# Convolution stage of a two-layer hybrid decoder: page lookups placed ahead of the second convolution, sampled units from point 17 of TensorE's stream

## The chip, the cores and the metric

The kernel runs on 1 core of one Trainium2 chip. A core has five engines that run side by side, each with a queue of its own that it works through in order: TensorE (PE in the profile; its weight loads are PEld), VectorE (DVE), ScalarE (ACT), GpSimd (POOL) and SyncE (SP, which only issues transfers). They wait for one another by semaphores. The metric is the device time of one execution in microseconds, as the median of several; lower is better.

## The reference, cut to what matters

One inference step of two layers over two groups: a prompt of 1024 tokens, and 8 sampled sequences of 8 tokens each with 8192 tokens of paged past. Layer 0 is sparse attention: an indexer scores all past keys, each sampled token keeps its best 256, and attends to those alone.

```python
idx, valid = _indexer_topk(iq, iw, ik_all, q_pos, 256)
phys = page_table[pidx // PAGE_SIZE]      # 64 pages of 128 rows per sequence
off = pidx % PAGE_SIZE
k_sel = cache_k[phys, off]; v_sel = cache_v[phys, off]
...
logits = q . k_sel ; p = softmax(logits) ; o = p . v_sel
```

Layer 1 is a gated DeltaNet. Its input projection gives 3072 channels (q, k, v) that go through a causal convolution of four taps over time and a SiLU:

```python
y = sum(xp[:, i:i + T] * w[i] for i in range(4))
return silu(y), xp[:, T:]
```

## The kernel before, in words

The stage in question is `conv_attend` (from L1391). It does two independent things at once: layer 1's projection and convolution for the prompt, and layer 0's attention for the 64 sampled tokens. The prompt's rows of layer 1 are already transposed in `xT`.

**The convolution's stream.** The 3072 channels are cut into 24 chunks (`NCH`) of 128. For a chunk TensorE computes two halves of 512 tokens, each by 8 matrix products over the 1024 inputs (recorded as 16 matmuls), into the two accumulators `acc[:, s, :]`. A half is cut in two, so that the stage has 96 *points* (`POINTS = 4 * NCH`, `at = 4 * c + 2 * s + q`, from L1655 on): a point is 8 recorded matmuls (L1661) and whatever is hung behind it. Before it writes half `s` of chunk `c`, TensorE waits until ScalarE has copied that half of chunk `c - 1` out of the accumulator (`x_ok`).

ScalarE (from L1677) does for each chunk, in this order: `take_half(c, 0)`, the copy of the first half into `xp[:, c % 2]` (L1685), which from chunk 2 on waits for the convolution of chunk `c - 2`; `gate(c - 1)`, the tanh of the chunk before (L1694), which waits for that chunk's convolution; `take_half(c, 1)`. VectorE does `gated_conv(c - 1)` (L1768) and then `conv(c)` (L1758 and three times L1760). SyncE stores the result and loads the weights of three chunks ahead.

**The sampled attention.** Its top 256 of each of two halves of the past are found before the stage. VectorE merges them at the stage's start (`merged()`, L1770 to L1791), then looks the page numbers up in the page table by comparing against each of its entries: `page_rows(u)` does 16 comparisons (L1797) and a reduction (L1799), for u = 0 and 1. `rows()` (L1801 to L1805) turns both into row addresses and signals `phys_ok`. TensorE turns them round (`row_turns()`, L1574) at point `ROWS_AT`. `row_numbers()` on VectorE (L1809) waits for that and writes `rowidx` as integers. Only then can GpSimd start its gathers: one indirect DMA of 128 key rows (`kg`, L1550) or value rows (`vg`, L1557) each, 128 of either kind, keys in a ring of 16 and values in a ring of 32.

`biases()` (L1812 to L1817) makes the masks' inputs, TensorE spreads them at the four points from `MASKS_AT` on (`mask(t)`, L1580 and L1581), and `masks()` on VectorE (L1823, L1824) takes them, waiting for each of the four. `queries()` (L1828, L1831) puts queries and gates into place.

The attention itself is cut into 186 *units* (`NU`). Unit j turns the keys of gather j + 1 (L1590, written to `tpk`), forms the dot products of gather j (L1601, it needs ScalarE's copy of the keys into `ktg`, L1708), and from unit 58 on weighs the values of gather j - 58 (L1632). So units 0 to 57 are key work alone, 58 to 127 are mixed, 128 to 185 are value work alone. Logits, exponentials and probabilities of the four groups of 16 tokens are hung behind fixed units. The units are spread evenly over the points `FIRST` to `LAST - 1`:

```python
n = LAST - FIRST
return range(NU * (k - FIRST) // n, NU * (k + 1 - FIRST) // n)
```

Before, `FIRST = 27` and `LAST = 92`: 65 points, of which 56 have three units and 9 have two. ScalarE and VectorE go through the same points in the same order, so the units' work on them stands at fixed places between their convolution work: on ScalarE the units of a point stand behind whatever of `take_half` and `gate` the point has.

VectorE's order is written out by hand at L1886 to L1911: `merged()`, and then, in each chunk c, the attention work due, `gated_conv(c - 1)`, `conv(c)`, and behind `conv(c)` the extra steps of that chunk. Before: `page_rows(0)` and `queries()` in chunk 0, `page_rows(1)` and `rows()` in chunk 1, `biases()` in chunk 2, `row_numbers()` in chunk 3, `masks()` in chunk 4, `step_sizes()` in chunk 2 and `decays()` in chunk 5 (both for layer 1's gates; ScalarE has its own `decays()` behind `gate(3)`).

Of the kernel before, what the change touches and what calls it, by code (L numbers as in the profile page):

```python
# [1390 lines left out]
def conv_attend(nc, env, between):  # L1391
# [15 lines left out]
    LOGITS, EXPS, PROBS, WEIGH, AHEAD = 2, 10, 20, 26, 12  # L1407
    NU = NK + TU + WEIGH
    POINTS = 4 * NCH
    FIRST = 27  # L1410
    LAST = POINTS - 4
    ROWS_AT, MASKS_AT = 22, 23
    GATES_AT = 4

    def units(k):

        if not FIRST <= k < LAST:
            return range(0)
        n = LAST - FIRST
        return range(NU * (k - FIRST) // n, NU * (k + 1 - FIRST) // n)  # L1420

    point_of = {j: k for k in range(POINTS) for j in units(k)}
    with ExitStack() as ctx:
# [320 lines left out]
        def _(dve):  # L1744
# [4 lines left out]
            def conv(c):  # L1749
                dve.wait_ge(x_ok, 2 * (c + 1))  # L1750
                if c >= YR:
                    dve.wait_ge(st[c % YR], 16 * (c // YR))
                out = y[:, c % YR, :]
                for i in range(4):
                    tap = cw[:, i * NCH + c:i * NCH + c + 1]
                    src = xp[:, c % 2, i:i + SEQ]
                    if i == 0:
                        ins = dve.tensor_scalar(out, src, tap, None, ALU.mult)  # L1758
                    else:
                        ins = dve.scalar_tensor_tensor(out, src, tap, out, ALU.mult, ALU.add)  # L1760
                    if i < 3:
                        link(ins)
                ins.then_inc(conv_ok, 1)

            def gated_conv(c):
                yv = y[:, c % YR, :]
                dve.wait_ge(th_ok, c + 1)
                dve.scalar_tensor_tensor(yv, th[:], 1.0, yv, ALU.add, ALU.mult).then_inc(silu_ok, 1)  # L1768

            def merged():  # L1770
                dve.wait_ge(sel_in, 16 * (3 + 2 * DB))
                link(dve.tensor_copy(idxf[:], top_i[:]))
                link(dve.tensor_scalar(idxf[:], idxf[:], 2.0, off[:], ALU.mult, ALU.add))
                link(dve.tensor_copy(rv[:], top_v[NS:P, ::-1]))
                link(dve.tensor_copy(ri[:], idxf[NS:P, ::-1]))
                link(dve.tensor_tensor(take[:], idxf[0:NS, :], ri[:], ALU.is_lt))
                link(dve.tensor_tensor(key[:], top_v[0:NS, :], rv[:], ALU.is_equal))
                link(dve.tensor_tensor(take[:], take[:], key[:], ALU.mult))
                link(dve.tensor_tensor(key[:], top_v[0:NS, :], rv[:], ALU.is_gt))
                link(dve.tensor_tensor(take[:], take[:], key[:], ALU.max))  # L1780
                link(dve.tensor_tensor(key[:], idxf[0:NS, :], ri[:], ALU.subtract))
                link(dve.tensor_tensor(key[:], key[:], take[:], ALU.mult))
                link(dve.tensor_tensor(key[:], key[:], ri[:], ALU.add))
                link(dve.tensor_copy(keyi[:], key[:]))
                link(dve.tensor_scalar(pgi[:], keyi[:], 7, None, ALU.arith_shift_right))
                link(dve.tensor_scalar(ofi[:], keyi[:], 127, None, ALU.bitwise_and))
                link(dve.tensor_copy(pg[:], pgi[:]))
                dve.tensor_copy(of[:], ofi[:])
                dve.tensor_copy(ptf[:], pti[:])
                dve.tensor_copy(pg2[0:NS, :], pg[:])  # L1790
                link(dve.tensor_scalar(pg2[NS:, :], pg[:], float(-NPG // 2), None, ALU.add))  # L1791

            def page_rows(u):

                for g in range(NPG // 4):
                    n = u * NPG // 4 + g
                    ins = dve.tensor_scalar(found[:, g, :], pg2[:], float(n), ptf[:, n:n + 1], ALU.is_equal, ALU.mult)  # L1797
                link(ins)
                link(dve.tensor_reduce(phys2[:, u, :], found[:].rearrange("p g k -> p k g"), AX.X, ALU.add))  # L1799

            def rows():  # L1801
                link(dve.tensor_tensor(phys2[:, 0, :], phys2[:, 0, :], phys2[:, 1, :], ALU.add))
                link(dve.tensor_copy(phys[:], phys2[NS:, 0, :]))
                link(dve.tensor_tensor(phys[:], phys[:], phys2[0:NS, 0, :], ALU.add))
                dve.scalar_tensor_tensor(phys[:], phys[:], float(PAGE), of[:], ALU.mult, ALU.add).then_inc(phys_ok, 1)  # L1805

            def row_numbers():
                dve.wait_ge(row_t, 1)
                dve.tensor_copy(rowidx[:].rearrange("p a b -> p (a b)"), lgt[:, 0:2 * NS]).then_inc(row_ok, 1)  # L1809

            def biases():
                link(dve.tensor_scalar(bias[:], key[:], float(PAST), -BIG, ALU.is_ge, ALU.mult))  # L1812
                for s in range(DS):
                    ins = dve.tensor_scalar(hit[:, s, :], key[:], float(PAST + s), 0.0, ALU.is_equal, ALU.add, accum_out=sel[:, s:s + 1])
                link(ins)
                for a in range(4):
                    ins = dve.tensor_scalar(selb[:, a, :], sel[:], -1.0, BIG, ALU.add, ALU.mult)  # L1817
                ins.then_inc(mask_ok, 1)

            def masks():  # L1820
                for t in range(NQT):
                    dve.wait_ge(mask_done, t + 1)
                    dve.tensor_copy(mask_s[:, t, :], lgt[:, 0:TOPK])  # L1823
                    dve.tensor_tensor(mask_n[:, t, :], lgt[:, TOPK:TOPK + 32], cmn[:], ALU.add).then_inc(mask_ok, 1)  # L1824

            def queries():
                dve.wait_ge(loads, 64)
                dve.tensor_copy(qTq[:], qs[:].rearrange("p h q -> p q h")).then_inc(qTq_ok, 1)  # L1828
                dve.wait_ge(gT_done, 1)
                for a in range(2):  # L1830
                    ins = dve.tensor_copy(gT[:, 4 * a:4 * a + 4, :].rearrange("p a b -> p (a b)"), tpk[:, a, 0:256])  # L1831
                ins.then_inc(gT_ok, 1)
# [26 lines left out]
            def attend(k0, k1):  # L1859

                for j in range(NU):
                    if not k0 <= point_of[j] < k1:
                        continue
                    for t in range(NQT):
                        b = TU * (t + 1)
                        if j == b + LOGITS:
                            shifted(t)
                        if j == b + EXPS:
                            normed(t)
                        if j == b + PROBS:  # L1870
                            copy_probs(t)
                        if j == b + WEIGH + TU - 1:
                            gated(t)

            def step_sizes():
                link(dve.tensor_tensor(t1[:], ba[:, :, H:], dtb[:].unsqueeze(1).broadcast_to([P, NB, H]), ALU.add))
                dve.scalar_tensor_tensor(t2[:], t1[:], -1.0, t1[:], ALU.mult, ALU.max).then_inc(gb, 1)

            def decays():
                dve.wait_ge(ga, 1)  # L1880
                link(dve.tensor_scalar(beta, beta, 1.0, None, ALU.add))
                link(dve.reciprocal(beta, beta))
                dve.wait_ge(ga, 2)
                link(dve.scalar_tensor_tensor(t1[:], t1[:], 0.0, t2[:], ALU.max, ALU.add))
                dve.scalar_tensor_tensor(g_dec, t1[:], -1.0, al[:].unsqueeze(1).broadcast_to([P, NB, H]), ALU.mult, ALU.mult)
            between(dve, NX - NX_C, NX)  # L1886
            merged()
            for c in range(NCH):
                attend(4 * c, 4 * c + 2)
                if c >= 1:  # L1890
                    gated_conv(c - 1)
                attend(4 * c + 2, 4 * c + 4)
                conv(c)
                if c == 0:
                    page_rows(0)
                    queries()
                if c == 1:
                    page_rows(1)
                    rows()
                if c == 2:  # L1900
                    biases()
                if c == 3:
                    row_numbers()
                if c == 4:
                    masks()
                if c == GATES_AT - 2:
                    step_sizes()
                if c == GATES_AT + 1:
                    decays()
# [1154 lines left out]
```

## Time and profile before

| | us |
|---|---|
| three runs | 2374.79, 2382.32, 2385.66 |
| median | 2382.32 |
| profiled execution, its own time | 2389.49 |
| its span, first to last instruction | 2387.7 |
| TensorE matmuls busy | 2129.1 (89%) |
| VectorE busy | 1410.2 (59%) |
| ScalarE busy | 675.5 (28%) |
| GpSimd busy | 532.8 (22%) |
| mean granted clock of TensorE | 0.932 |
| convolution stage, start of the first and of the last matmul of L1661 | 1231.9 and 1733.8 |

The busy times are shares of the whole span, over stages with different limits. For a change in one stage the timeline of that stage says more: when each engine did what, how long it sat idle before an instruction, and which engine's work released it. The granted clock is the share of full speed (2.4 GHz) that TensorE was given; 0.5 is its lower level (1.2 GHz). Busy matmul time is modelled from pipelined matmuls, so steps of TensorE are measured here from the start of one point to the start of the next.

### The profile page before, as it was taken

What the parts mean: (1) busy time and instruction counts of PE and PEld (TensorE: products, weight loads), DVE (VectorE), ACT (ScalarE), POOL (GpSimd) and SP (SyncE); (2) the same over time, 40 slices, a digit from 0 to 9 for tenths busy, and PEclk for the clock granted to TensorE, in tenths of its full rate; (3) what the DMA queues carried; (4) which work ended last, traced back from release to release, by engine and by line L of the source; (5) the groups of instructions that cost most, each with busy time, mean ns of one, the idle gap of its engine ahead of it and who ended that gap; (6) DMA issues with size and microseconds to landing.
All of it is one profiled execution on the core that took longest, in us unless ns stands there. A gap on an engine that the chain in (4) does not pass through costs nothing. (4 is left out here: it accounts for less than half of the span.)

```text
span 2387.7 us, 25209 instructions
## 1 busy us (share of the span) xinstructions
PE 2129.1 (89%) x9095; PEld 1288.9 (54%) x9095; DVE 1410.2 (59%) x2468; ACT 675.5 (28%) x1683; POOL 532.8 (22%) x534
## 2 busy tenths in 40 slices
PE   6969999799995899997999999999967599999997
PEld 5544553344443556663544556675522487777774
DVE  2368998888786677864767423223313366666662
ACT  2315651111112233322102222221101333444331
POOL 2110210111110000000210567777000312332320
PEclk8779999899997999998999999999989679999998
DMA  4022423010104111003211345445274714223210
GB/s 124 11 73 74 138 71 108 11 44 23 44 22 184 63 45 56 33 9 143 84 53 53 121 125 153 135 135 151 98 252 138 235 37 119 78 62 88 73 43 27
DMA packets 164579, 211.26 MB, mean 88 GB/s; under 512 B 49920, under 2 KB 113720, under 8 KB 164408
## 3 DMA queue, kind: packets, MB, share of 16 engines
q1 hardware_dynamic: 139188, 149.85, 19.7%
q0 software_dynamic: 16896, 50.35, 6.9%
q10 hardware_dynamic: 8372, 9.44, 1.2%
q8 instruction: 74, 1.21, 0.2%
q14 instruction: 49, 0.40, 0.1%
HBM read 164.03 MB, written 45.57 MB: 88 GB/s over the span
## 5 line engine op out<-in xcount | busy, mean ns | idle before, releaser
L1661 PE MATMUL acc_ch<-xnT,w_ch 128*128 128x512 f32 x768 | 358.4, 616 | 0.0
L1661 PEld LDWEIGHTS acc_ch<-xnT,w_ch 128*128 128x128 f32 x768 | 144.7, 196 | 156.5 <-issue 156.2
L780 PE MATMUL acc<-w_qg,xnT 128*128 128x512 f32 (+1 forms) x432 | 198.6, 618 | 0.0
L1550 POOL DMA_INDIRECT kg<-in_cache_k,rowidx x128 | 133.5, 1043 | 141.1 <-DVE rowidx L1809 82.0
L926 DVE MAX8 top_v<-scores 128x8 f32<-128x4100 f32 x32 | 141.7, 4428 | 0.6
L780 PEld LDWEIGHTS acc<-w_qg,xnT 128*128 128x128 f32 (+1 forms) x432 | 82.2, 193 | 110.3 <-issue 110.3
L928 DVE FIND_INDEX8 top_i<-top_v,scores 128x8 uint32<-128x4100 f32 x32 | 141.5, 4422 | 0.0
L930 DVE MATCH_REPLACE8 scores<-top_v,scores 128x4100 f32<-128x4100 f32 x32 | 141.2, 4413 | 0.0
L1557 POOL DMA_INDIRECT vg<-in_cache_v,rowidx x128 | 129.2, 1009 | 39.0 <-issue 34.4
L780 PE MATMUL acc<-w_kvq,xnT 128*128 128x512 f32 (+1 forms) x288 | 130.1, 611 | 3.7 <-PEq L535 3.7
L2622 PE MATMUL PB<-w_out_dn,ogT_dn 128*128 128x512 f32 x288 | 129.5, 604 | 4.0 <-DVE rhs L2886 3.2
L1338 PE MATMUL acc_dn<-w_z,xnT 128*128 128x512 f32 (+1 forms) x384 | 125.3, 483 | 0.2 <-DMA w_z<-in_dn_w_in 0.2
L1091 PE MATMUL ring<-w_out_att,ogT_blk 128*128 128x512 f32 x256 | 111.4, 593 | 0.9 <-ACT ogT_blk L1123 0.9
L111 DVE TENSOR_SCALAR_CACHE_REDUCE junk_topk_s<-key_mask,bs_cand 128x640 f32<-128x640 f32 (+2 forms) x112 | 100.4, 934 | 4.1 <-DMA new_causal<-in_c_new_causal 2.1
L1054 PE MATMUL ring<-kT,q_blk 128*128 128x512 f32 (+3 forms) x192 | 77.7, 517 | 22.7 <-DMA q_blk<-qT_d 17.9
L1685 ACT COPY x_pad<-acc_ch 128x512 f32<-128x512 f32 x48 | 28.1, 585 | 246.2 <-PE acc_ch L1661 246.2
L1338 PEld LDWEIGHTS acc_dn<-w_z,xnT 128*128 128x128 f32 x384 | 63.8, 192 | 62.1 <-issue 61.3
L780 PEld LDWEIGHTS acc<-w_kvq,xnT 128*128 128x128 f32 (+1 forms) x288 | 54.1, 190 | 77.3 <-issue 77.2
L1760 DVE SCALAR_TENSOR_TENSOR y_ch<-x_pad,conv_w,y_ch 128x1024 f32<-128x1024 f32 x72 | 92.5, 1284 | 2.6
L1154 DVE CUSTOM_DVE_ANT_0 lm<-ring,key_mask 128x128 f32<-128x128 f32 (+7 forms) x64 | 48.2, 754 | 76.6 <-PE ring L1054 76.2
L2622 PEld LDWEIGHTS PB<-w_out_dn,ogT_dn 128*128 128x128 f32 x288 | 54.3, 193 | 67.8 <-issue 63.4
L1076 PE MATMUL o_blk<-v_nat,pT_blk 128*128 128x128 f32 x576 | 79.0, 285 | 12.3 <-DVE og_blk L1167 11.6
(395 smaller groups left out, 3794.3 us busy)
## 6 DMA issues: line engine op xcount, KB each, us to landing
w_ch<-in_dn_w_in SPq DMA_DIRECT2D x24, 512.0 KB, 5.0
qkv_d<-y_ch SPq DMA_DIRECT2D x24, 512.0 KB, 5.8
qkv_t<-qkv_d SPq DMA_DIRECT2D x8, 1536.0 KB, 8.1
w_ch_s<-in_dn_w_in SPq DMA_DIRECT2D x5, 2048.0 KB, 8.6
x<-in_x_all SPq DMA_DIRECT2D x9, 512.0 KB, 4.3
gz_t<-z_d SPq DMA_DIRECT2D x9, 512.0 KB, 3.8
y_t<-y_d SPq DMA_DIRECT2D x9, 512.0 KB, 4.6
out_y_all<-y_t SPq DMA_DIRECT2D x9, 512.0 KB, 2.6
```

Of the source, the lines that this page charges most:

```text
L111: ins = dve.tensor_scalar(junk[:, a:a + w], block(i), thr(s), 0.0, op, ALU.add, accum_out=cnt[:, s:s + 1])
L780: ins = pe.matmul(acc[rows(n), k % ACC, :], xnT[:, kk, cols(n)], w[:, kk, :], start=(kk == 0), stop=(kk == KT - 1))
L926: link(dve.max(v, scores[:]))
L928: dve.max_index(top_i[:, 8 * r:8 * r + 8], v, scores[:])
L930: link(dve.match_replace(scores[:], v, scores[:], -3e38))
L1091: ins = pe.matmul(dst[:, a:a + 512], ogT[:, h, :], wo[:, h, a:a + 512], start=(h == 0), stop=(h == H - 1))
L1338: ins = pe.matmul(acc[:, 3 * (n % 2) + c, 0:w], xT[:, k, n * P:(n + 1) * P], wz[:, k, a - CONV:a - CONV + w], start=(k == 0), stop=(k == K ...
L1550: pool.indirect_dma_start(kg[:, j % KR, :], None, ck, bass.IndirectOffsetOnAxis(ap=rowidx[:, u % 2, t * QT + u // 2:t * QT + u // 2 + 1], ...
L1557: pool.indirect_dma_start(vg[:, v % VR, :], None, cv, bass.IndirectOffsetOnAxis(ap=rowidx[:, u % 2, t * QT + u // 2:t * QT + u // 2 + 1], ...
L1661: ins = pe.matmul(acc[:, s, :], w[:, c % WR, k, :], xT[:, k, s * 512:(s + 1) * 512], start=(k == 0), stop=(k == KT - 1))
L1760: ins = dve.scalar_tensor_tensor(out, src, tap, out, ALU.mult, ALU.add)
L2622: ins = pe.matmul(PB[:, c, :], ogT[:, h, :], wo[:, h, r * 512:(r + 1) * 512], start=(h == 0), stop=(h == H - 1))
```

## The change

All is in `conv_attend`. The units begin at point 17 (`FIRST`), so they spread over 75 points: 36 with three units, 39 with two. The rows are turned round at point 12 in place of 22, the masks spread at points 17 to 20 in place of 23 to 26. On VectorE `page_rows(0)` goes ahead of `conv(0)`. Behind `conv(0)` now come `page_rows(1)`, `rows()` and `row_numbers()`, behind `conv(1)` `queries()` and `biases()`, behind `conv(3)` `masks()`. No instruction is added or removed on any engine.

```diff
--- before.py
+++ after.py
@@ -1407,9 +1407,9 @@
     LOGITS, EXPS, PROBS, WEIGH, AHEAD = 2, 10, 20, 26, 12
     NU = NK + TU + WEIGH
     POINTS = 4 * NCH
-    FIRST = 27
+    FIRST = 17
     LAST = POINTS - 4
-    ROWS_AT, MASKS_AT = 22, 23
+    ROWS_AT, MASKS_AT = 12, 17
     GATES_AT = 4
 
     def units(k):
@@ -1885,6 +1885,7 @@
                 dve.scalar_tensor_tensor(g_dec, t1[:], -1.0, al[:].unsqueeze(1).broadcast_to([P, NB, H]), ALU.mult, ALU.mult)
             between(dve, NX - NX_C, NX)
             merged()
+            page_rows(0)
             for c in range(NCH):
                 attend(4 * c, 4 * c + 2)
                 if c >= 1:
@@ -1892,16 +1893,13 @@
                 attend(4 * c + 2, 4 * c + 4)
                 conv(c)
                 if c == 0:
-                    page_rows(0)
-                    queries()
-                if c == 1:
                     page_rows(1)
                     rows()
-                if c == 2:
+                    row_numbers()
+                if c == 1:
+                    queries()
                     biases()
                 if c == 3:
-                    row_numbers()
-                if c == 4:
                     masks()
                 if c == GATES_AT - 2:
                     step_sizes()
```

## Rows read from the trace of the kernel before

**Rows 1.** Windows: start:end, length, PE, PEld, DVE, ACT, POOL, granted clock, DMA, GB/s.

```profile
1456.00:1630.00 174.00, 174.00 (x933) 119.43 (x934) 44.88 (x52) 40.22 (x100) 133.81 (x132) 0.96 0.48 142
```

**Rows 2.** Waits from 1200 to 1740 us: us in total, times, longest.

```profile
PE ltp L1601 <- ACT ktg L1708: 5.7, 5, 4.4
...
POOL kg L1550 <- DVE rowidx L1809: 82.0, 1, 82.0
...
POOL kg L1550 <- PE tpk L1590: 27.8, 24, 4.9
```

**Rows 3.** Timeline of TensorE, points 6 to 22: start, us, instructions, idle before.

```profile
1255.89 58.63 PE L1661 MATMUL acc_ch<-xnT,w_ch 128*128 128x512 f32 x136
1314.46 0.33 PE L1574 MATMUL lgt<-ident,phys 64*128 64x64 f32 x2
```

**Rows 4.** Timeline of TensorE, points 27, 28, 29 and 38.

```profile
1332.31 3.70 PE L1661 MATMUL acc_ch<-xnT,w_ch 128*128 128x512 f32 x8
...
1340.81 1.01 PE L1601 MATMUL ltp<-qTq,ktg 128*128 128x4 f32 x4 [4.36 <-ACT ktg L1708]
...
1342.85 5.46 PE L1661 MATMUL acc_ch<-xnT,w_ch 128*128 128x512 f32 x8
...
1350.08 3.68 PE L1661 MATMUL acc_ch<-xnT,w_ch 128*128 128x512 f32 x8
...
1400.26 3.68 PE L1661 MATMUL acc_ch<-xnT,w_ch 128*128 128x512 f32 x8
```

**Rows 5.** Timeline of ScalarE, chunks 3 and 6.

```profile
1291.29 1.06 ACT L1694 ACTIVATE th_ch<-y_ch 128x1024 f32<-128x1024 f32 x1 [7.04 <-DVE y_ch L1760]
1292.25 0.57 ACT L1685 COPY x_pad<-acc_ch 128x512 f32<-128x512 f32 x1
...
1338.73 1.06 ACT L1694 ACTIVATE th_ch<-y_ch 128x1024 f32<-128x1024 f32 x1 [10.89 <-DVE y_ch L1760]
...
1340.39 0.64 ACT L1708 COPY ktg<-tpk 128x256 f32<-128x256 f32 x2
```

**Rows 6.** Timeline of VectorE, chunks 0 to 5.

```profile
1249.18 0.75 DVE L1758 TENSOR_SCALAR y_ch<-x_pad,conv_w 128x1024 f32<-128x1024 f32 x1 [1.74 <-ACT x_pad L1685]
...
1253.81 4.29 DVE L1797 TENSOR_SCALAR scores<-page_of_half,pt_rows 128x256 f32<-128x256 f32 x16
...
1265.35 0.60 DVE L1828 COPY qTq<-qs 128x512 f32<-128x512 f32 x1
...
1272.29 4.28 DVE L1797 TENSOR_SCALAR scores<-page_of_half,pt_rows 128x256 f32<-128x256 f32 x16
...
1285.42 1.21 DVE L1768 SCALAR_TENSOR_TENSOR y_ch<-th_ch,y_ch 128x1024 f32<-128x1024 f32 x1
...
1314.83 0.29 DVE L1809 CAST rowidx<-lgt 128x128 uint32<-128x128 f32 x1 [13.98 <-PE lgt L1574]
...
1320.79 0.42 DVE L1823 COPY mask_s<-lgt 128x256 f32<-128x256 f32 x1
...
1338.61 0.19 DVE L1881 TENSOR_SCALAR beta<-beta 128x64 f32<-128x64 f32 x1
```

**Rows 7.** Windows of 6 us behind idle times and in slow points, columns as before.

```profile
477.00:483.00 6.00, 5.02 (x14) 2.39 (x15) 3.07 (x11) 1.78 (x7) 2.19 (x2) 1.00 0.55 213
516.00:522.00 6.00, 4.90 (x10) 2.40 (x10) 2.97 (x11) 1.90 (x7) 2.17 (x2) 0.72 0.49 193
...
1458.00:1464.00 6.00, 6.00 (x19) 2.93 (x18) 2.10 (x2) 0.18 (x1) 4.48 (x6) 0.72 0.76 260
...
1623.00:1629.00 6.00, 6.00 (x18) 2.98 (x18) 2.12 (x2) 0.00 (x0) 4.48 (x6) 0.72 0.77 267
```

**Rows 8.** Timeline of TensorE, starts of three mixed points.

```profile
1501.43 3.68 PE L1661 MATMUL acc_ch<-xnT,w_ch 128*128 128x512 f32 x8
...
1508.11 3.68 PE L1661 MATMUL acc_ch<-xnT,w_ch 128*128 128x512 f32 x8
...
1513.88 3.68 PE L1661 MATMUL acc_ch<-xnT,w_ch 128*128 128x512 f32 x8
```

## The prediction, made before the change was timed

> **What bounds the kernel now.** First I read the page: TensorE is the busiest engine, and the stage of the change, the second convolution, lies at 1232 to 1735 us. Then windows over that stage: in the stretch where keys and values are both consumed TensorE has no idle time at all, while GpSimd is about three quarters busy [rows 1]. Then the waits in the stage. TensorE waits long for one thing only, 4.36 us for ScalarE's copy of the first keys; it never waits for a gathered row. GpSimd waits 82 us for the row numbers, and after that it waits for TensorE to free its key buffers [rows 2]. So the stage lasts as long as TensorE's stream: 96 points of convolution work plus what is put behind them. An earlier gather by itself shortens nothing.
>
> The pace of a point: 17 points without units lie between 1255.89 and 1314.46, so 58.57/17 = 3.445 us each [rows 3]. Point 27, the first with units, starts at 1332.31, and point 29 at 1350.08: 17.77 us for two points with 2 + 3 = 5 units. In the middle stand the 4.36 us idle, and after it point 28's matmuls take 5.46 in place of 3.68 us, at a lower clock. From 1350.08 to 1400.26 lie 9 points with 26 units: (50.18 - 9 x 3.445)/26 = 0.738 us per unit [rows 4]. So the disturbance costs 17.77 - 2 x 3.445 - 5 x 0.738 = 7.2 us.
>
> Why it is there: ScalarE copies the first keys at 1340.39, right behind the tanh of chunk 5 and its second half copy, and that tanh waited 10.89 us for VectorE [rows 5]. VectorE was late because it stood in masks(), which waits for TensorE's point 26, with chunk 5's convolution queued behind. This is the pattern to look for: **VectorE waits for a late point of TensorE, ScalarE waits for VectorE's next convolution, TensorE waits for ScalarE.**
>
> **The change part by part.**
>
> *The lookups.* No instruction is added or removed; 33 VectorE instructions for each lookup move. One lookup takes 1253.81 to 1265.35 = 11.54 us, the second with rows() 1272.29 to 1285.42 = 13.13 us, one convolution 1249.18 to 1253.81 = 4.63 us [rows 6]. VectorE was free at 1249.18 - 1.74 = 1247.44. So: first lookup to 1258.98, conv(0) to 1263.61, second lookup and rows() to 1276.74. ScalarE's tanh of chunk 0 waits for conv(0) and its copy for chunk 1's second half comes at about 1265.2; TensorE needs that at point 10, at 1255.89 + 4 x 3.445 = 1269.67. Hidden, with 4.5 us to spare; if that cover went, TensorE would stall there.
>
> *The row numbers at point 12.* TensorE ends point 12 at 1255.89 + 7 x 3.445 = 1280.01, so it finds the rows ready and VectorE waits for it, 3.3 us. The cast begins 0.37 us after the turning of the rows began (1314.46 to 1314.83) [rows 3, 6], at 1280.38. What is queued behind the waiting instruction is gated_conv(0) and conv(1). From the cast's start to a convolution's end took 1314.83 to 1320.79 = 5.96 us [rows 6], so conv(1) ends at 1286.34, where before it ended at 1272.29. Who waits for it: ScalarE's tanh of chunk 1, which stands ahead of the copy of chunk 2's second half out of the accumulator. Tanh begins 0.12 us after the convolution's end (1338.61 to 1338.73) [rows 5, 6], the copy 0.96 us after that (1291.29 to 1292.25) and takes 0.57 [rows 5]; TensorE resumed at 1340.81, 0.42 us after ScalarE began the copy of the keys, whose own length is about 0.37, so 0.05 us after its end [rows 4, 5]. Together 1288.04. TensorE wants that accumulator at point 14, at 1280.01 + 0.26 (turning) + 3.445 = 1283.72. **A new stall of 4.3 us at point 14.** The order in the code leaves no way around it: the wait is real unless one of these durations shrinks.
>
> *Its clock.* Seven idle times of 3.47 us of the head projection lie between dense matmuls like this one. After six of them the granted clock over the next 6 us is 0.72, once 1.00; I show one of each [rows 7]. The levels are 1.2 and 2.4 GHz, so 0.72 on average loses (1 - 0.72) x 6 = 1.7 us of full-speed work. Bounds: 0 (the one at 1.00) and 2.8, what is left of the old disturbance beside its idle time (7.2 - 4.36). I take 1.7, the six of seven. New stall in all: 6.0 us.
>
> *The first units from 27 to 17.* The old 7.2 us go: masks() now waits for point 20, conv(4) ends some 7 us after it and tanh a little later, while TensorE next needs ScalarE behind that tanh for the keys of point 22, about 10.6 us after point 20 (two points and five units). So 3 us to spare, and that wait is late next. The ring has to fill once all the same: a first copy of keys that TensorE waits for in full, 0.4 us, the length of one copy in the double copy of 0.64 [rows 5]; bounds 0 and 1. The gathers start 34.5 us earlier (cast at 1280.38, not 1314.83) and the keys are wanted at point 17, at about 1302, 20 us later; GpSimd has nothing queued behind them, and SP's issues keep their order. store(0) stands in SP's queue behind the load for chunk 6, which waits for the end of chunk 3, after gated_conv(0) in either kernel: nothing. queries() and biases() end at about 1291, ten us before point 17 wants them: nothing.
>
> *The spread of the units.* 186 units over 75 points in place of 65: 36 points with three and 39 with two, where there were 56 and 9. A mixed point (key and value work) with three units took 1501.43 to 1508.11 = 6.68, with two 1508.11 to 1513.88 = 5.77 us [rows 8]. Less 3.445 that is 3.24 and 2.33, so 1.08 and 1.165 us per unit: two-unit points are a little dearer. The mixed stretch has 20 threes and 4 twos now, 74.1 us for 68 units; after, 13 and 15 for 69 units, 77.1. For the same 70 units: 76.3 against 78.1, **+1.9 us**. The key-only and value-only stretches I cost at nothing; bounds 0 and the same surcharge again, 1.9.
>
> *Clock falls in the mixed stretch.* There are four between 1456 and 1630, all in the point after one with three units, each with a granted clock of 0.72 to 0.77 over 6 us (first and last shown) [rows 7], so 1.6 us each. Two-unit points break up the long runs of small matmuls. In proportion to three-unit points: 4 x 13/20 = 2.6 falls, -1.4 x 1.6 = **-2.2 us**. Bounds: 4.7 falls and none. The Trainium skill, "TensorE: Matmul & The Clock Gate", section on psum-queue depth-cycling, says that TensorE's micro-idles between groups of matmuls make its clock oscillate, a cost paid at each burst. The trace shows falls with TensorE recorded busy throughout [rows 1], which such idles too short to see would explain; by that rule the count follows the number of groups, which is the second rival below.
>
> **The sum**: new stall 4.3 + its clock 1.7 - old disturbance 7.2 + filling 0.4 + spread 1.9 - clock falls 2.2 = **-1.1 us**. The profiled execution took 2389.49 us (span 2387.7), so its like would take 2388.4; the median shown, 2382.32, lies 7.2 below, and I forecast 2381.2.
>
> **The rivals.**
>
> 1. *No new stall.* VectorE's wait costs TensorE nothing, because ScalarE's copy is early enough. For it: VectorE waited 14 us for the row numbers before and TensorE ran on. Against: there the late convolution (1320.79) had point 26 as its deadline, the one ahead of 1332.31; here it has point 14, at 1283.72, 3.3 us after the cast begins. Gain 1.1 + 6.0 = 7.1: 2375.2. Chance 0.05.
> 2. *Slower: the clock of the mixed stretch.* Falls come by group, not by three-unit point: 4 x 28/24 = 4.7 in place of 2.6. Then -1.1 + 2.1 x 1.6 = +2.2: 2384.5. Place: 28 points from about 1445 to 1625; price 1.6 each; from four falls on (the sum is then +1.1) it decides. For it: mixed points are the only ones with such falls besides the stalls. Against: none stands behind a two-unit point. This is the skill's rule above. Chance 0.18.
> 3. *No falls at all* in the mixed stretch: -1.1 - 2.6 x 1.6 = -5.3: 2377.0. For it: two in three of the old mixed points ran without. Chance 0.12.
> 4. *The gathers were the bound*, and the end moves with their start, 34.5 us: 2347.8. For it: GpSimd is at its rate in the mixed stretch [rows 1]. Against: TensorE waits for no row [rows 2]. Chance 0.02.
>
> The forecast itself, a stall moved rather than removed and a time that cannot be told from before, has 0.6; 0.03 is left for what I have not seen, such as TensorE caught behind ScalarE's decays at point 18, where I count 2.4 us to spare.
>
> **How the numbers follow.** About 0.5% or 12 us is what a measurement of this kernel can tell from no change. Forecast and rivals 1 to 3 all lie within it: 0.95 of the cases, less what unknown costs and the median's own scatter (2374.79 to 2385.66) can push over an edge. Faster 0.06, same 0.88, slower 0.06. The range covers -7.1 to +2.2, widened by about 3 us on each side for that scatter and the bounds of the spread: 2373 to 2388.
>
> **What would show each step.** VectorE's cast of the row numbers at about 1280, conv(1) ending at about 1286; TensorE idle some 4 us ahead of point 14 for ScalarE's half copy; a half-speed point behind it; no long wait at the first keys of point 17; GpSimd starting at 1281; two-unit mixed points of 5.8 us; 2 or 3 falls in the mixed stretch; the stage ending within a few us of 1735. A stage that ends 5 us or more earlier, or TensorE without a wait at point 14, would prove the reasoning wrong, and so would a TensorE wait for gathered rows.

## The result, and the profile after

The changed kernel took 2392.3 us, median of 17 runs, against 2381.11 for the kernel before, also 17. The medians lie 11.2 us apart, the means (2390.1 and 2382.0) 8.1. The ratio, which goes by the means, is 1.0034 with a 95% interval of 1.0021 to 1.0047, so **about 8 us slower**. 2392.3 lies outside the range of the forecast. The profiled execution took 2385.80 us (span 2384.0), less than the one of before: it is one of the quicker ones of the changed kernel, and the one of before one of its slower. Spans of single executions say little here; the stages have to be compared.

What was forecast for the order of the work is there. First TensorE's timeline, points 13 to 17 (start, us, instructions, idle before and its releaser), beside [rows 3, 4]:

```profile
1272.70 0.33 PE L1574 MATMUL lgt<-ident,phys 64*128 64x64 f32 x2
1272.96 3.70 PE L1661 MATMUL acc_ch<-xnT,w_ch 128*128 128x512 f32 x8
1280.74 15.42 PE L1661 MATMUL acc_ch<-xnT,w_ch 128*128 128x512 f32 x32 [4.07 <-ACT x_pad L1685]
...
1297.75 0.61 PE L1601 MATMUL ltp<-qTq,ktg 128*128 128x4 f32 x4 [0.24 <-ACT ktg L1708]
```

TensorE stands 4.07 us ahead of point 14 for ScalarE's half copy, and only 0.24 at the first keys, where it stood 4.36 before. VectorE's and ScalarE's timelines show the chain behind it, beside [rows 5, 6]:

```profile
1273.07 0.29 DVE L1809 CAST rowidx<-lgt 128x128 uint32<-128x128 f32 x1 [2.88 <-PE lgt L1574]
1273.28 1.21 DVE L1768 SCALAR_TENSOR_TENSOR y_ch<-th_ch,y_ch 128x1024 f32<-128x1024 f32 x1
...
1275.19 3.93 DVE L1760 SCALAR_TENSOR_TENSOR y_ch<-x_pad,conv_w,y_ch 128x1024 f32<-128x1024 f32 x3
```

```profile
1279.15 1.06 ACT L1694 ACTIVATE th_ch<-y_ch 128x1024 f32<-128x1024 f32 x1 [16.06 <-DVE y_ch L1760]
1280.12 0.57 ACT L1685 COPY x_pad<-acc_ch 128x512 f32<-128x512 f32 x1
```

The cast waits for TensorE's point 12; conv(1) is queued behind it and ends at 1279.04; tanh begins at 1279.15; the copy ends at 1280.69; TensorE goes on at 1280.74. (The stage began 6.7 us earlier in this execution than in the one of before, so all starts are that much earlier than in the forecast.) The gathers begin at 1273.65, having waited 46.8 us in place of 82.0, and TensorE waits for none of them.

The surprise is further on. Windows of the changed kernel: start:end, length, then PE, PEld, DVE, ACT, POOL busy, granted clock, DMA share, GB/s. The first is behind the stall at point 14, the second nearly all of the mixed stretch, the others two of the seven slow points in it:

```profile
1280.00:1286.00 6.00, 5.26 (x9) 2.40 (x10) 5.90 (x25) 1.36 (x4) 4.84 (x4) 0.72 0.32 91
...
1418.00:1602.00 184.00, 184.00 (x917) 120.62 (x917) 44.92 (x50) 41.18 (x100) 134.63 (x138) 0.94 0.47 140
...
1474.00:1480.00 6.00, 6.00 (x18) 2.91 (x17) 0.00 (x0) 0.35 (x2) 4.48 (x6) 0.72 0.35 106
...
1570.00:1576.00 6.00, 6.00 (x18) 2.95 (x18) 0.00 (x0) 0.35 (x2) 4.48 (x6) 0.72 0.35 103
```

TensorE has no idle time in 184 us, and still its clock is at 0.94. It falls to half speed **seven** times (about 1474, 1488, 1509, 1543, 1556, 1570 and 1598), each worth (1 - 0.72) x 6 = 1.7 us, where before it fell four times [rows 7]. The window of before over about the same work (912 matmuls, here 917; before's fourth fall begins just behind it, at 1622.8):

```profile
1451.00:1621.00 170.00, 169.66 (x912) 116.01 (x911) 40.83 (x47) 40.94 (x102) 130.70 (x130) 0.97 0.46 137
```

At such a fall TensorE's timeline shows a longer point. Here a three-unit point, and the point behind it, whose eight matmuls take 5.38 us in place of 3.68:

```profile
1467.60 3.68 PE L1661 MATMUL acc_ch<-xnT,w_ch 128*128 128x512 f32 x8
...
1474.27 5.38 PE L1661 MATMUL acc_ch<-xnT,w_ch 128*128 128x512 f32 x8
```

The stage, from the start of its first L1661 matmul to that of its last, took 504.7 us (1225.2 to 1729.9) against 501.9 (1231.9 to 1733.8): 2.8 us longer.

### The profile page after: what moved, and what is told of

It is laid out like the page before. It is cut to its first block and busy times, and to the rows that moved or that the text cites. A ratio compares the mean times of both kernels' runs of the same rounds, so it can differ in the third digit from the quotient of the medians.

```text
span 2384.0 us, 25208 instructions
## 1 busy us (share of the span) xinstructions
PE 2131.4 (89%) x9095; PEld 1286.7 (54%) x9095; DVE 1410.2 (59%) x2468; ACT 676.0 (28%) x1683; POOL 534.1 (22%) x534
## 3 DMA queue, kind: packets, MB, share of 16 engines
q1 hardware_dynamic: 139188, 149.85, 19.7%
## 5 line engine op out<-in xcount | busy, mean ns | idle before, releaser
L1661 PE MATMUL acc_ch<-xnT,w_ch 128*128 128x512 f32 x768 | 364.2, 622 | 4.1 <-ACT x_pad L1685 4.1
L1661 PEld LDWEIGHTS acc_ch<-xnT,w_ch 128*128 128x128 f32 x768 | 145.4, 198 | 160.7 <-issue 155.6
L1550 POOL DMA_INDIRECT kg<-in_cache_k,rowidx x128 | 135.2, 1056 | 107.2 <-DVE rowidx L1809 46.8
L1768 DVE SCALAR_TENSOR_TENSOR y_ch<-th_ch,y_ch 128x1024 f32<-128x1024 f32 x24 | 29.4, 1224 | 110.3 <-ACT th_ch L1694 110.3
```

Of the source, the lines that this page charges most:

```text
L1550: pool.indirect_dma_start(kg[:, j % KR, :], None, ck, bass.IndirectOffsetOnAxis(ap=rowidx[:, u % 2, t * QT + u // 2:t * QT + u // 2 + 1], ...
L1661: ins = pe.matmul(acc[:, s, :], w[:, c % WR, k, :], xT[:, k, s * 512:(s + 1) * 512], start=(k == 0), stop=(k == KT - 1))
```

## The experiments

Twelve kernels ran, each 12 times, beside 34 or 35 runs of the kernel before in the same job. The table gives the ratio to before, the mean granted clock over all executions with that of the kernel before in its job, and from the profiled execution the length of the stage, the clock loss in it (1 minus the granted clock, summed over windows of 2 us), the difference of the two, and the falls in the mixed stretch (one for each 1.7 us lost). The last four kernels ran on another chip than the others; each ratio is to runs of before on the same chip, while their stages are set beside those of before and of the changed kernel on another.

| kernel | ratio (95%) | clock, before's | stage | lost | stage - lost | falls |
|---|---|---|---|---|---|---|
| before, first profile | | | 501.9 | 12.9 | 489.0 | 4 |
| before again | 1.0010 (0.9990 to 1.0031) | 0.9334, 0.9346 | 500.5 | 12.1 | 488.4 | 4 |
| changed, first profile | 1.0034 (1.0021 to 1.0047) | | 504.7 | 15.6 | 489.1 | 7 |
| changed again | 1.0025 (1.0006 to 1.0044) | 0.9338, 0.9351 | 504.6 | 15.5 | 489.1 | 7 |
| units at 27 | 1.0010 (0.9993 to 1.0027) | 0.9364, 0.9351 | 500.2 | 10.2 | 490.0 | 3 |
| units at 17 to 81 | 1.0013 (0.9995 to 1.0031) | 0.9348, 0.9351 | 499.3 | 10.3 | 489.0 | 3 |
| numbers after conv(1) | 1.0014 (0.9993 to 1.0034) | 0.9334, 0.9351 | 503.4 | 18.2 | 485.2 | 9 |
| mixed threes | 0.9986 (0.9963 to 1.0008) | 0.9367, 0.9346 | 495.5 | 4.4 | 491.1 | 0 |
| mixed twos | 0.9999 (0.9979 to 1.0018) | 0.9363, 0.9346 | 496.8 | 6.2 | 490.6 | 0 |
| mixed 3, 3, 2, 2 | 1.0025 (1.0006 to 1.0043) | 0.9316, 0.9346 | 501.6 | 12.0 | 489.6 | 4 |
| before, mixed 3, 2 | 1.0043 (1.0026 to 1.0060) | 0.9327, 0.9367 | 508.1 | 19.7 | 488.4 | 8 |
| before, mixed threes | 1.0027 (1.0012 to 1.0042) | 0.9350, 0.9367 | 508.8 | 16.4 | 492.4 | 6 |
| mixed threes, numbers after conv(1) | 0.9976 (0.9958 to 0.9994) | 0.9385, 0.9367 | 491.6 | 4.5 | 487.1 | 1 |
| mixed twos, numbers after conv(1) | 0.9973 (0.9959 to 0.9986) | 0.9355, 0.9367 | 491.3 | 3.5 | 487.8 | 0 |

The mean clock is that of the whole program. Outside of this stage the fourteen profiles lost 128 to 157 us of clock, whatever the kernel. Between 100 and 200 us, long before the stage, seven of them lost 8.5 us and seven 18.4 to 22.5, and of the two profiles of the kernel before one is of either kind, as of the two of the changed kernel. So the mean clock says how much was lost, not where, and a whole time can hide or mimic a few us of this stage.

The two theories at the start: that the new spread of the units makes TensorE's clock fall more often (C), or that the new stall at point 14 costs more than reckoned (S).

**The changed kernel again**, unedited.

> The changed kernel again, unedited. Theory C (the clock of the mixed stretch: alternating three-unit and two-unit points let TensorE's clock fall 7 times there instead of 4, 1.7 us each): ratio to before 1.002 to 1.005, and the profile again shows 5 to 9 falls in the mixed stretch, whatever else differs. Theory S (the new stall at point 14 costs more than the old one did): the same ratio, but falls in the mixed stretch may be as few as before (3 to 5) with the ratio unchanged.

It was 1.0025, with seven falls at the same places. The slowdown is real, and "changed minus before" in the stage is 504.6 - 500.5 = 4.1 and 2.8 us, nearly all of it clock: stage less loss differs by 0.1 and 0.7 us.

**Units at 27.**

```diff
-    FIRST = 17
+    FIRST = 27
```

> Changed kernel with the units from point 27 again, so 56 three-unit and 9 two-unit points as before; VectorE's new order, rows at point 12 and masks at 17 to 20 stay. The stall at point 14 (4.3 us and its clock 1.7) is still there, the stall at the first keys (7.2) is not. Theory C: falls in the mixed stretch as before, 3 to 5; -7.2 + 0.4 + 6.0 = -0.8 us, ratio about 1.000. Theory S: as slow as the changed kernel, 1.003 or more.

The stall at point 14 is there (4.1 us), the falls are three, the stage 500.2. Its interval, 0.9993 to 1.0027, holds what C expected and leaves out S's 1.003. So the new order of VectorE, which trades the old disturbance for the new stall, comes out even: it does not make the slowdown by itself.

**Units at 17 to 81**: the spread of before at the place of after.

```diff
-    LAST = POINTS - 4
+    LAST = POINTS - 14
```

> Changed kernel with the units at points 17 to 81 in place of 17 to 91: 65 points, 56 three-unit and 9 two-unit, and ten points without units at the end. Only the spread differs from the changed kernel. Theory C: 3 to 5 falls in the mixed stretch, ratio about 1.000 (-0.8 us). Theory S: no difference from the changed kernel, 1.003. A third theory, that the early start (point 17, beside the masks) costs the time, also gives 1.003 here, but 1.000 for the kernel with units from 27.

Three falls, a stage of 499.3, 5.4 us shorter than the changed kernel's with the same start, order and stall. The ratio, 1.0013 up to 1.0031, does not separate the theories alone; the stage does, and the start at point 17 is cleared.

**The row numbers after conv(1).**

```diff
                     rows()
-                    row_numbers()
                 if c == 1:
+                    row_numbers()
                     queries()
```

> Changed kernel with row_numbers() behind conv(1) in place of ahead of gated_conv(0); nothing else. The wait at point 14 should shrink from 4.1 us to under 1 us (conv(1) ends at about 1282 on the scale of the trace of before). Theory C: 4.3 + 1.7 us less than the changed kernel less what is left of the wait, so some 2 to 3 us over before, ratio 1.001, with falls in the mixed stretch still more than before unless their phase is moved. Theory S: at or below before, 0.9995 or less.

TensorE's timeline of this kernel, points 6 to 17:

```profile
1278.89 0.33 PE L1574 MATMUL lgt<-ident,phys 64*128 64x64 f32 x2
1279.15 17.68 PE L1661 MATMUL acc_ch<-xnT,w_ch 128*128 128x512 f32 x40
```

The 40 matmuls of points 13 to 17 run through, and stage less loss falls from 489.1 to 485.2: the stall was worth 3.9 us. The ratio, 1.0014 (0.9993 to 1.0034), holds the 1.001 of theory C and just the 0.9995 of S, and so separates nothing. There were nine falls, and the window over the mixed stretch shows how the gain was given back (1423 to 1607 us, columns as above):

```profile
1423.00:1607.00 184.00, 184.00 (x906) 120.52 (x904) 41.22 (x47) 40.87 (x100) 132.88 (x135) 0.92 0.45 133
```

**Three units in every mixed point**, from point 46, with two key-only units per point ahead of it.

```diff
-        if not FIRST <= k < LAST:
-            return range(0)
-        n = LAST - FIRST
-        return range(NU * (k - FIRST) // n, NU * (k + 1 - FIRST) // n)
+        for p0, p1, u0, u1 in ((17, 46, 0, 58), (46, 69, 58, 127), (69, 92, 127, 186)):
+            if p0 <= k < p1:
+                return range(u0 + (u1 - u0) * (k - p0) // (p1 - p0), u0 + (u1 - u0) * (k + 1 - p0) // (p1 - p0))
+        return range(0)
```

> Changed kernel, same points 17 to 91, units spread otherwise: two per point for the key-only units (29 points), three for all mixed units (23 points), 59 value units over the last 23. Theory C1 (alternation: a three-unit and a two-unit mixed point in turn make TensorE's clock fall again and again, 14 us apart): 3 to 5 falls in the mixed stretch as before, stage about 5 us shorter than the changed kernel's 504.7, ratio to before about 1.000. Theory C2 (falls by number of groups, 4 x 23/24): the same 3 to 5. Theory C3 (falls in proportion to three-unit points, as forecast): 4.6 falls. Theory S (the stall, not the clock): 1.003.

**Two units in every mixed point**: the same edit with `((17, 36, 0, 57), (36, 71, 57, 127), (71, 92, 127, 186))`.

> Changed kernel, points 17 to 91: three key-only units per point (19 points), two mixed units per point (35 points), 59 value units over 21 points. C3 (three-unit points make the falls): none in the mixed stretch, -12 us of clock against the changed kernel's profile, ratio 0.998 to 1.000. C2 (by groups): 4 x 35/24 = 6 falls, ratio 1.003. C1 (alternation only): 0 to 4, ratio 1.000.

The ratios were 0.9986 (0.9963 to 1.0008) and 0.9999 (0.9979 to 1.0018). Neither had a fall there; for the threes every count that was forecast had been three or more. The mixed stretch of the threes (1446 to 1603), and of the twos (1414 to 1606):

```profile
1446.00:1603.00 157.00, 157.00 (x893) 110.68 (x892) 39.97 (x46) 39.24 (x98) 120.45 (x121) 1.00 0.48 141
```

```profile
1414.00:1606.00 192.00, 191.49 (x960) 124.60 (x958) 53.62 (x57) 44.81 (x107) 133.38 (x136) 1.00 0.46 137
```

The granted clock is 1.00 throughout both, with the same units as in the changed kernel's 0.94. The pair settles two questions. Falls do not go by three-unit points, as I had forecast: 23 of them gave none. Nor by the number of groups, as the second rival had it: 35 groups gave none. The loss comes with the **mixture** of two-unit and three-unit points. Both stages are 8 to 9 us shorter than the changed kernel's. The twos have one fall elsewhere, at 1358.1, among the key-only points of three units each.

**3, 3, 2, 2 in place of 3, 2, 3, 2**, by a list of the units of each point.

```diff
-        n = LAST - FIRST
-        return range(NU * (k - FIRST) // n, NU * (k + 1 - FIRST) // n)
+        return range(sum(COUNTS[:k - FIRST]), sum(COUNTS[:k + 1 - FIRST]))
```

> Changed kernel with the mixed points' units in the order 3, 3, 2, 2 in place of 3, 2, 3, 2 (14 and 14); all other points as in the changed kernel. The same units, groups and nearly the same three-unit points: only the order differs. C1 (alternation): fewer falls, 3 to 5 in place of 7, about -5 us in the stage. C2 and C3 (numbers of groups or of three-unit points): 6 to 8 falls, no difference from the changed kernel.

The profile had four falls, as C1 expected, and a stage 3.1 us shorter than the changed kernel's, for about 5. The time did not follow: 1.0025 (1.0006 to 1.0043), the same as the changed kernel, and the lowest mean clock of the table. So this experiment leaves C1 open. The places of the falls hardly differ from one execution to the next: the two profiles of the changed kernel have their seven at the same seven points, and the two of before share three of four. In which stage the other executions lost their clock is not recorded.

The places speak for C1. Nine profiles have both sizes of points in the mixed stretch: before and changed, twice each, units at 27, units at 17 to 81, numbers after conv(1), this one, and the kernel before with 3, 2, 3, 2, which follows below. They have 48 slow points there, and 46 of them stand behind a three-unit point. 40 of them stand behind a three-unit point that itself follows a two-unit point. There are 76 such places in all, so about half of them are slow; of the 168 other points of these stretches 8 are. The kernel before has 4 such places, the changed kernel 13, this one 7, the equal kernels one or none. This was read afterwards, and no kernel was built to test it.

**The kernel before again.**

> The kernel before, unedited, for a second profile of it and for the scatter of a comparison of like with like. All theories: ratio 1.000 within 0.002. C1 to C3 and the forecast: 3 to 5 falls in the mixed stretch again. If there are 7 or more here, the four of the first profile were chance and the count of falls explains nothing.

1.0010, with 1.000 inside the interval: what such a comparison scatters by. Four falls again.

**The kernel before with 3, 2, 3, 2.** The same edit as above on the kernel before, with `FIRST = 27` and 28 mixed points of two and three units in turn.

> The kernel before (its order, its points 27 to 91, its stall at the first keys) with its mixed units spread over 28 points, two and three in turn, and three or four per point for the key-only units. Theory C (a mixed stretch in which two-unit and three-unit points take turns loses TensorE's clock more often than one of equal points): 6 to 9 falls in place of 4, clock loss of the whole program up by 5 to 9 us, ratio 1.002 to 1.004 with nothing of the new order in it. Theory S (the new stall and order): 1.000.

1.0043. The mean clock is 0.9327 against 0.9367, and 0.0040 x 2385 = 9.5 us; the mean times differ by 2390.9 - 2381.3 = 9.6. Nothing of the new order is in this kernel. The windows over its mixed stretch, 1436 to 1625 us:

```profile
1436.00:1625.00 189.00, 188.75 (x945) 124.78 (x944) 46.06 (x51) 42.52 (x104) 144.96 (x145) 0.93 0.48 140
```

**The spread alone, put into the old kernel, makes a slowdown**, and stage less loss stays at 488.4 while the clock loss in the stage goes to 19.7 us, from 12.9 and 12.1.

**The kernel before with mixed threes**: the edit of the mixed threes, with 27 in place of 17.

> The kernel before with three mixed units in every mixed point (points 46 to 68), three or four key-only units per point before and two or three value units after. Theory C: no falls or one in the mixed stretch in place of 4, ratio 0.997 to 0.999. Theory S: 1.000.

Both theories failed: 1.0027. The waits of TensorE in the stage and the places where they fall say why:

```profile
PE tpk L1590 <- DMA kg<-in_cache_k,rowidx: 3.6, 2, 2.9
```

```profile
1559.53 0.44 PE L1590 MATMUL tpk<-ident,kg 128*128 128x128 f32 x2 [0.72 <-DMA kg<-in_cache_k,rowidx]
...
1577.75 0.44 PE L1590 MATMUL tpk<-ident,kg 128*128 128x128 f32 x2 [2.85 <-DMA kg<-in_cache_k,rowidx]
```

Here alone TensorE waits for gathered rows. GpSimd issues them without a pause, as its timeline shows:

```profile
1449.05 0.95 POOL L1550 DMA_INDIRECT kg<-in_cache_k,rowidx  x1 [0.30 <-issue]
1450.31 1.10 POOL L1557 DMA_INDIRECT vg<-in_cache_v,rowidx  x1 [0.30 <-issue]
```

One takes 1.25 us (1446.56 to 1447.80, say), a mixed unit needs two, so 2.5 us, while TensorE at three units per point needs 6.68/3 = 2.23. Over some 70 units GpSimd loses 19 us to TensorE and has to have that lead beforehand. The keys of gather 58 were issued 34.7 us before TensorE turned them in the changed kernel with mixed threes, which has two key-only units per point, and 17.0 us here, with three or four; for gather 100 it was 19.7 and 4.7. Three of the six falls of this profile stand right behind the two late rows, at 1560.6 and (6.42 us for eight matmuls) at 1579.5. The other three do not: one at 1455.6, before any late row, and two at 1610.7, 30 us after the last. Equal points, then, are not free of falls in every kernel.

**Both mends**: mixed threes or mixed twos, and the row numbers after conv(1).

> Changed kernel with both mends: three units in every mixed point, and row_numbers() behind conv(1). Theory C and the stall add up: 0 to 1 falls in the mixed stretch, no wait at point 14, stage about 490 us in place of 504.7, ratio to before 0.995 to 0.998. If the falls in the late-numbers kernel (9 in its profile) were caused by the missing stall, they come back here and the ratio is 1.000.

> Changed kernel with two units in every mixed point (35 points) and row_numbers() behind conv(1). Theory C: no falls in the mixed stretch, no wait at point 14; stage 490 to 492 us, ratio 0.996 to 0.999.

0.9976 and 0.9973: the stages took 491.6 and 491.3 us, 13 less than the changed kernel's and 9 to 11 less than before's. Both are faster than the kernel before, by 6 us, with both intervals below 1, though the mean clock of the twos is not above before's (0.9355 and 0.9367). In the twos a wait of 1.3 us for the half copy is left. The nine falls of the late numbers did not come back with equal points: the threes had one, behind the point in which a group's weighing begins (one product more, L1627), the twos none.

## Why the prediction was wrong

**The new stall**: right. 4.3 us forecast, 4.07 measured, in the place and through the chain named; its mend saved 3.9 us of stage less loss. **Its clock**: right for the changed kernel, 0.72 over 6 us, 1.7 in both profiles. But in three other kernels (units at 27, units at 17 to 81, and 3, 3, 2, 2) the same stall of 4.1 us was followed by a loss of 3.4, beyond the bounds of 0 to 2.8.

**The old disturbance of 7.2 us**: gone. The wait at the first keys is 0.24 us, for a filling of 0.4 forecast. The cover behind masks() held.

**The spread of the units**: mis-sized. 1.9 us forecast from one two-unit point of 5.77; most two-unit points of the changed kernel take 5.61. These are the starts of a three-unit, a two-unit and the next point in it:

```profile
1424.41 3.68 PE L1661 MATMUL acc_ch<-xnT,w_ch 128*128 128x512 f32 x8
...
1431.09 3.68 PE L1661 MATMUL acc_ch<-xnT,w_ch 128*128 128x512 f32 x8
...
1436.70 3.68 PE L1661 MATMUL acc_ch<-xnT,w_ch 128*128 128x512 f32 x8
```

6.68 + 5.61 less two times 3.445 is 5.40 for five units, 1.08 each, as in three-unit points. The true surcharge is near 0.

**Clock falls in the mixed stretch**: the step that failed. Forecast -2.2 us by "in proportion to three-unit points, 2.6 falls"; in the profiles there were seven, (7 - 4) x 1.7 = +5.1. The place was right: the falls do stand behind three-unit points, six of seven in the changed kernel too. The proportion was wrong. With 20 of 24 points of three units the profile of before could not tell "behind a three-unit point" from "behind a three-unit point that follows a two-unit one", and while the change takes three-unit points away, it raises the number of the latter from 4 to 13. The second rival had the right term and sign, and its price of 1.6, but not its law, and so no more than +2.2.

With the measured terms the sum is 4.1 + 1.7 - 7.2 + 0.2 + 0 + 5.1 = +3.9 us. The stage was 2.8 us longer in the first pair of profiles, with 0.8 us less clock loss at its start, at 1225, than in the profile of before: 3.6. So the sum closes on a profile. It does not close on the mean of the first comparison, which says 8.1 (5.0 to 11.2); it lies within that of the second, 4.5 (1.4 to 10.5). The changed kernel's mean clock beside before's accounts for 0.0013 x 2385 = 3.1 of the 4.5 us by which the means of the second comparison differ. Where in the program the other executions lose the rest stays open, since only profiled ones show it; the two sizes of loss between 100 and 200 us, 10 to 14 us apart, are enough to shift a mean of 12 or 17 runs by a few us. Why unequal points should make the clock fall and equal ones not stays open too. The runs show that unequal points bring falls in either kernel's order and that equal ones are nearly free of them in the changed kernel's; they do not show the mechanism.

**The gathers**: the forecast said an earlier start is worth nothing by itself, and that held for the change (units at 27 against units at 17 to 81: 490.0 and 489.0 less loss). But it had missed what an early start of the units allows: fewer key-only units per point, and so the lead of the gathers that an equal three-unit mixed stretch needs. Early gathers alone do not give it: with units at 27 the lead at gather 58 was 22.6 us, as before.

A slip without weight: a lookup is 17 VectorE instructions, not 33; both together are 34.

## What to carry to other kernels

When an engine that waits is moved, follow the queue behind it to the next engine with a deadline; here that gave the new stall to a few tenths of a microsecond. Work hung evenly by integer division behind a stream makes unequal groups; where TensorE is the bound and its matmuls are small, count the windows with a lowered clock before and after, and try equal groups: here the stage took 8 to 9 us less. Do not take a law of such falls from one profile in which nearly all places are of one kind. And look at what the rest of the program scatters by before a few us of the whole time are put down to one stage.

## What the runs showed of the hardware

TensorE's clock fell to half with the engine recorded busy throughout, at a loss of 1.7 us each time. In the mixed stretch of the changed kernel's order this did not happen when points were equal (granted clock 1.00 over 157 and 192 us), but for one fall in the kernel of threes with late numbers. It happened up to nine times when they were unequal (0.92 over 184 us). Behind an idle time of 4.1 us the loss was 1.7 us in four profiles and 3.4 in three. An indirect transfer of GpSimd, of 128 rows, took 1.25 us from start to start.

The Trainium skill, "TensorE: Matmul & The Clock Gate", section on psum-queue depth-cycling, tells of a kernel in which frequent micro-idles between groups of matmuls make the clock oscillate. The trace here records no idle time in the 184 us of the changed kernel with seven falls, and no run can show whether there are any too short to be recorded. The forecast's second rival had drawn from it that more groups mean more falls; that is not borne out here, 35 equal groups had none.
